# Seven-product matmuls in a two-layer encoder: feed-forward chunks in groups of 6, 6 and 10, with the output products of two groups inside the chain

## The chip, the cores and the metric

One core of one Trainium2 chip runs the whole program. The metric is the device time of one execution in microseconds.

## The reference

One inference step of a two-layer encoder trunk over T = 544 columns (512 of a prompt and 32 of a sample), model width 1024, feed-forward width 2816. Each layer is a half feed-forward block, a mixer (retention and stick-breaking attention in the first layer, band attention and a state-space recurrence in the second), and another half feed-forward block. The change touches the four feed-forward blocks only:

```python
def swiglu(x, w_in, w_out):
    gate, up = jnp.split(x @ w_in, 2, axis=-1)
    return (jax.nn.silu(gate) * up) @ w_out

# each layer l
x = x + 0.5 * swiglu(rms_norm(x, norm_g[l, 0]), ffn_w_in[l, 0], ffn_w_out[l, 0])
...                                     # the mixer
x = x + 0.5 * swiglu(rms_norm(x, norm_g[l, 2]), ffn_w_in[l, 1], ffn_w_out[l, 1])
```

## The kernel before

Activations lie transposed: `x` and the normed `u` are 8 rows of chunks (128 partitions) by 544 columns, in halves of HT = 272 columns. Everything that TensorE multiplies is split into a high part rounded to fp32r and a low part with the remainder, and a product is high x high + high x low + low x high: three matmuls of 128x128 by 128x272. A weight pair (two row blocks of 128 outputs) comes by DMA from SyncE into one of two buffers `wraw`; the next load but one waits for the low part of the present pair (`w_split`).

A feed-forward block has 22 input pairs (gate row and up row of a chunk of the hidden width), which give the activation chunks `a`, and output pairs that add to `x`. In the kernel before the 22 chunks are two groups of GC = 11. The order is: input pairs of group 0, 4 output pairs with K = 11 chunks, input pairs of group 1, 4 output pairs again.

There are two forms of product. The ordinary one (`product`, matmul in L600) takes K x 3 x 2 matmuls for each row block, so 2 x 48 = 96 for an input pair with K = 8. The other (`sevens`, matmul in L661) takes a pair of row blocks as a 2 x 2 block product (the halves of K, the halves of the columns, two row blocks) with seven half-size products in place of eight: 7 x 4 x 3 = 84 matmuls. It needs sums of weight quarters (A11, S1, S2, A12, S3, A22, S4) and sums of activation quarters (`tt`: E1, E2 and two T's). The first two pairs of each block are ordinary (LEAD = 2), the other 20 are seven-product.

One seven-product pair is a period, and neighbouring periods are interleaved. TensorE's order is `one(p)`, `four(last)`, `three(last)`, `five(p)`, `six(p)`, `two(p)`, `seven(p)`, each 12 matmuls. The other engines work through fixed lists, in order:

- ACT (`seven_acts`): snapshot7 of last (L1712), high parts and copies of weight quarters, snapshot1 (L1703), gate of last = silu (L1716), high_s1 (L1682), snapshot2 (L1708), glu_high of last (L1722), high_s2 (L1688), high_a12 (L1672). Snapshots copy a PSUM bank, since the products are summed up in it; `four(last)` waits for snapshot7 of last.
- DVE (`seven_vecs`): c22 of last (L2264), sum1 of the next weights (L2219), c12 (L2259), sum2 (L2226), gate (L2270 or L2272 and L2273), sum3, low1, glu (L2279 and L2280), sum4 (L2237), glu_low (L2290), low2 (L2246), c11 (L2252).
- POOL (`seven_lows`): low parts (L502) of A12, S3, A11 of the next, A22, S4, and silu x rstd (L525). In ordinary pairs POOL makes high part (L565) and low part (L567).

Middle periods run in hardware loops (`periods`), the first and the last ones are written out. Before each block the sums of `u` are made by four DVE operations of 1088 columns (L2154 to L2162) with ACT high parts (L1622) and DVE low parts (L2166). Output products are added to `x` by DVE in `residual` (L2116).

Of the kernel before, what the change touches and what calls it, by code (L numbers as in the profile page):

```python
# [9 lines left out]

# [13 lines left out]
P = 128  # L24
# [8 lines left out]
G = 2  # L33
GC = FC // G
PAST = 256
QK = 4 * P
LEAD = 2
A11, S1, S2, A12, S3, A22, S4 = range(7)
X_BANK, V_BANK, F_BANK = [4, 0], 2, [3, 1]
A21_BANK, S1_BANK, S2_BANK = 5, 6, 7  # L40
# [67 lines left out]
def trunk(nc, ins, outs, ret_cdec):  # L108
    with ExitStack() as ctx:
# [6 lines left out]
        def sb(name, shape, dt=F32):  # L116
# [9 lines left out]
        a = sb("a", [GC, 2, T], F32R)  # L126
        w_at = at[0]
        wh = sb("wh", [2, 2 * GC * P], F32R)
        wl = place("wl", [2, 2 * GC * P], F32R, w_at + 4 * GC * P)
        wraw = sb("wraw", [2, 2 * GC * P])  # L130
# [10 lines left out]
        tg = sb("tg", [2, T])  # L141
# [3 lines left out]
        tab_at = at[0]  # L145
        bt = sb("bt", [SB_H, 512])
        tab = place("tab", [NTAB], F32, tab_at)
        free_at = at[0]

        tt = place("tt", [4, 2, 4, HT], F32R, tab_at)  # L150
        w0, w1, w2 = w_at, w_at + 8 * GC * P, tab_at + 64 * T
        ws = [[place(f"ws{b}{part}", [QK], F32R, off) for part, off in enumerate(offs)] for b, offs in enumerate((
            (w0, w0 + 4 * QK), (w0 + 8 * QK, w0 + 12 * QK), (w0 + 16 * QK, w2),
            (w1, w1 + 4 * QK), (w1 + 8 * QK, w1 + 12 * QK), (w1 + 16 * QK, w2 + 4 * QK),
            (w2 + 8 * QK, w2 + 12 * QK)))]
        xg = place("xg", [DC, T], F32, a_at + 5 * 8 * T)
        e1 = place("e1", [4, HT], F32, a_at + 5 * 8 * T + 4 * DC * T)
        e2 = place("e2", [4, HT], F32, a_at + 5 * 8 * T + 4 * DC * T + 16 * HT)
        s34 = place("s34", [2, QK], F32, sq_at)
# [112 lines left out]
        def t_of(i):  # L272

            return (e1[:], e2[:], xg[:, 0:4, HT:T], xg[:, 4:8, 0:HT])[i]


# [63 lines left out]
        early_done, a12_done, s2_done, s3_done = sem("early_done"), sem("a12_done"), sem("s2_done"), sem("s3_done")  # L340
# [3 lines left out]

        stages = []
        for f in range(2):
            stages += [(ins["wf_in"][f, 0], GC, DC), (ins["wf_out"][f, 0], DC // 2, GC),
                       (ins["wf_in"][f, 1], GC, DC), (ins["wf_out"][f, 1], DC // 2, GC)]
            if f == 0:
                stages += [(ins["w_ab"], 12, DC), (ins["w_abo"][0], DC // 2, DC // 2),  # L350
                           (ins["w_abo"][1], DC // 2, DC // 2)]
        for f in range(2, 4):
            stages += [(ins["wf_in"][f, 0], GC, DC), (ins["wf_out"][f, 0], DC // 2, GC),
                       (ins["wf_in"][f, 1], GC, DC), (ins["wf_out"][f, 1], DC // 2, GC)]
# [8 lines left out]
        FFN_STAGE = [0, 7, 11, 19]  # L363
        IN_STAGES = [st + d for st in FFN_STAGE for d in (0, 2)]


        SEVEN = {}
        whole = {}
        made, plain = 0, 0
        for n, (arr, count, K) in enumerate(stages):  # L370
            whole[n] = plain
            if n in IN_STAGES:
                lead = LEAD if n in FFN_STAGE else 0
                SEVEN[n] = (lead, count - lead, made)
                made += count - lead
                plain += lead
            else:
                plain += count
        AB_IN, AB_RET, AB_OUT, CD_V, CD_IN, CD_SSD, CD_OUT = 4, 5, 6, 15, 16, 17, 18
# [22 lines left out]

        def nth(base, j):

            it, c = j
            return base + c if it is None else 2 * it + (base + c)

        def here(j, k):

            return j[0] is None and j[1] == k  # L410

        def of(per, k, base, j):

            it, c = j
            n = per * (base + c - 1) + k
            return n if it is None else 2 * per * it + n

        def loads(first, j):

            it, c = j  # L420
            n = (first + c) // 2 + 1
            return 16 * n if it is None else 16 * (it + n)

        def next_(j):
            return j[0], j[1] + 1

        def last_(j):
            return j[0], j[1] - 1

        def periods(eng, n, body):  # L430

            body((None, 0))
            with eng.Fori(0, (n - 2) // 2) as it:
                body((it, 1))
                body((it, 2))
            for j in range(1 + 2 * ((n - 2) // 2), n - 1):
                body((None, j))
# [16 lines left out]
        def _(sp):  # L454
            for n, (arr, count, K) in enumerate(stages):
# [10 lines left out]
                if n == 0:  # L466
# [8 lines left out]
                    with sp.Fori(1, count // 2) as it:  # L475
                        for j in range(2):
                            load_after(2 * it + j, j)
                    load_after(count - 1, (count - 1) % 2)
# [8 lines left out]
        def _(pool):  # L487
# [3 lines left out]
            def seven_lows(n):  # L491

                first, c0, c1, _, _ = STAGE[n]
                lead, sevens, q0 = SEVEN[n]
                first, c0, c1 = first + lead, c0 + lead, c1 + lead

                def raw(j, quarter):
                    par_ = (first + j[1]) % 2
                    return wraw[:, par_, quarter * QK:(quarter + 1) * QK]

                def low(b, src):
                    return nc.gpsimd.tensor_tensor(ws[b][1][:], src, ws[b][0][:].bitcast(F32), ALU.subtract)  # L502

                def low_a11(j):
                    pool.wait_ge(raw_loaded[(first + j[1]) % 2], loads(first, j))
                    pool.wait_ge(near_high, of(4, 1, q0 + 1, j))
                    low(A11, raw(j, 0)).then_inc(w_split[0], 1)

                def period(j):
                    end = here(j, sevens - 1)  # L510
                    pool.wait_ge(near_high, of(4, 4, q0 + 1, j))
                    low(A12, raw(j, 1)).then_inc(mix_split, 1)
                    pool.wait_ge(far_high, of(3, 1, q0 + 1, j))
                    low(S3, s34[:, 0, :]).then_inc(mix_split, 1)
                    if not end:
                        low_a11(next_(j))
                    pool.wait_ge(far_high, of(3, 2, q0 + 1, j))
                    pool.wait_ge(w_sum, of(4, 4, q0 + 1, j))
                    low(A22, raw(j, 3)).then_inc(w_split[1], 1)
                    pool.wait_ge(far_high, of(3, 3, q0 + 1, j))  # L520
                    low(S4, s34[:, 1, :]).then_inc(mix_split, 1)
                    if not here(j, 0):
                        pool.wait_ge(sil_done, nth(FC * (IN_STAGES.index(n) // 2) + GC * (IN_STAGES.index(n) % 2) + lead,
                                                   j))
                        nc.gpsimd.tensor_tensor(sil[:], sil[:], rstd[:], ALU.mult).then_inc(silr_ready, 1)  # L525

                low_a11((None, 0))
                periods(pool, sevens, period)
                period((None, sevens - 1))

            for n, (arr, count, K) in enumerate(stages):
                first, c0, c1, _, _ = STAGE[n]

                def split(i, par_, it, j, behind=False):
# [4 lines left out]
                    for s in range(2):  # L539
# [13 lines left out]
                        if behind and s == 0:  # L553
                            pool.wait_ge(early_done, 2 * behind)
                            pool.wait_ge(s2_done, behind)
                        elif behind:
                            pool.wait_ge(prod_done[0], c0)
# [11 lines left out]

                if n in SEVEN:  # L570
                    lead, sevens, q0 = SEVEN[n]
                    for i in range(lead):
                        split(i, (first + i) % 2, i // 2, i % 2)
                    seven_lows(n)
                elif n - 1 in SEVEN:
                    lead, sevens, q0 = SEVEN[n - 1]
                    for i in range(count):
                        split(i, (first + i) % 2, i // 2, i % 2, q0 + sevens if i == 0 else False)
                else:
# [8 lines left out]
        def _(pe):  # L588
            def product(s, c, K, act_t, ready, base, k0=0, mixes=None, b0=0, after=None, between=None, early=0):
# [4 lines left out]
                for k in range(K):  # L594
                    if ready is not None:
                        pe.wait_ge(ready, mixes[k] if mixes else base + k + 1)
                    for w, parts in ((wh, (0, 1)), (wl, (0,))):
                        for part in parts:
                            for half in range(2):
                                last = nc.tensor.matmul(  # L600
                                    bank(b0 + 2 * s + half, 0, HT), w[:, s, k * P:(k + 1) * P],
                                    act_t[:, k0 + k, part, half * HT:(half + 1) * HT],
# [5 lines left out]
            def half_product(s, c, K, act_t, half, b):  # L608
# [3 lines left out]
                for k in range(K):  # L612
                    for w, parts in ((wh, (0, 1)), (wl, (0,))):
                        for part in parts:
                            last = nc.tensor.matmul(  # L615
                                bank(b, 0, HT), w[:, s, k * P:(k + 1) * P],
                                act_t[:, k, part, half * HT:(half + 1) * HT],
# [14 lines left out]
            def run(stage, act_t, ready, base, lo=0, hi=None, body=None):  # L632
# [3 lines left out]
                if hi - lo == 1:  # L636
                    product(0, c0 + lo, K, act_t, ready, base)
# [2453 lines left out]
```

## Time and profile before

| | us |
|---|---|
| median of 3 runs | 2120.77 |
| range of the runs | 2118.54 to 2122.8 |
| profiled execution | 2124.04 |
| its span | 2122.1 |

| engine | busy us | share of the span | instructions |
|---|---|---|---|
| PE | 2054.1 | 97% | 16420 |
| PEld | 2007.9 | 95% | 16420 |
| DVE | 1201.2 | 57% | 1821 |
| ACT | 847.4 | 40% | 1563 |
| POOL | 1213.1 | 57% | 800 |

PE is TensorE's matmuls, PEld its weight loads (they overlap), DVE is VectorE, ACT ScalarE, POOL GpSimd. The granted clock of TensorE is 0.988 of full speed in the mean, and 1.00 in the steady stretches. In a timeline row the columns are start, length, engine, line of the code, operation, what it writes and reads, and in brackets how long the engine was idle before it and which instruction ended that. Matmul lengths overlap: a row "x12" of length 1.67 us is followed by the next 1.5 us after its start. Operations of DVE and ACT overlap their successor by some 0.1 us in the same way.

### The profile page before, as it was taken

Reading aid. Unit: us, or ns where it says so; the run is one execution under the profiler, and the core shown is the slowest. Engines: PE = TensorE matmul, PEld = TensorE weight load, DVE = VectorE, ACT = ScalarE, POOL = GpSimd, SP = SyncE. Lnnn points to the kernel's source line nnn. Section 1 sums busy time; section 2 is a strip of 40 time slices with the busy share of each in tenths; the row PEclk is TensorE's granted clock in tenths of the full one; section 3 lists DMA queues with packets and bytes.
Section 4 is the critical chain, followed back from the end, with each engine's and each line's share of the span. In section 5 each row is a group of like instructions: output and inputs, shape, how many; then the busy total and the mean of one; then the engine's idle time right before and its main releaser. Section 6 shows DMA issues by size and latency. Waiting matters only on the chain.

```text
span 2122.1 us, 42859 instructions
## 1 busy us (share of the span) xinstructions
PE 2054.1 (97%) x16420; PEld 2007.9 (95%) x16420; DVE 1201.2 (57%) x1821; ACT 847.4 (40%) x1563; POOL 1213.1 (57%) x800
## 2 busy tenths in 40 slices
PE   7999999999999899999989999999999989999998
PEld 7999999999889899999989999999998789999997
DVE  6651665525756762465676326664976676615643
ACT  6630661121574560364156216511432445504621
POOL 4764776554315575676557657755532256756763
PEclk9999999999999999999999999999999999999999
DMA  3331222222112232223122212332210222322231
GB/s 134 105 116 67 99 107 106 77 101 71 65 52 81 80 107 93 74 104 112 67 80 99 102 68 99 114 114 104 86 60 31 87 100 80 114 75 99 100 107 46
DMA packets 31516, 190.05 MB, mean 90 GB/s; under 512 B 3872, under 2 KB 6432, under 8 KB 12960
## 3 DMA queue, kind: packets, MB, share of 16 engines
q1 hardware_dynamic: 24192, 173.43, 23.1%
q10 hardware_dynamic: 7200, 14.89, 2.0%
q8 instruction: 87, 1.43, 0.3%
q14 instruction: 37, 0.30, 0.0%
HBM read 180.81 MB, written 7.50 MB: 89 GB/s over the span
## 4 chain that ended last, share of the span: by engine, by line
PE 85%; DVE 5%; issue 4%; ACT 4%; POOL 2%; DMA 1%; ACTq 0%; POOLq 0%; DVEq 0%; SPq 0%
PE ps L600 35%; PE ps L661 34%; PE ps L615 7%; POOL ws L502 1%; PE ps L750 1%; ACT xg L1608 1%; DMA wraw<-in_wf_in 1%; PE ps L1433 1%; PE ps L777 0%; PE ps L1479 0%; DVE e L2157 0%; DVE tg L2280 0%; PE ps L1459 0%; PE ps L1084 0%; PE ps L1395 0%
## 5 line engine op out<-in xcount | busy, mean ns | idle before, releaser
L661 PE MATMUL ps<-tt,ws 128*128 128x272 f32 x3840 | 524.3, 289 | 7.7 <-ACT snap L1712 3.8
L661 PEld LDWEIGHTS ps<-tt,ws 128*128 128x128 f32 x3840 | 498.8, 189 | 11.5 <-ACT snap L1712 4.7
L600 PE MATMUL ps<-a,wh 128*128 128x272 f32 x3028 | 504.3, 288 | 0.0
L565 POOL TENSOR_SCALAR wh<-wraw 128x1408 fp32r<-128x1408 f32 (+2 forms) x160 | 184.0, 1150 | 551.0 <-PE ps L600 313.0
L502 POOL TENSOR_TENSOR ws<-wraw,ws 128x512 fp32r<-128x512 f32 x240 | 309.2, 1304 | 303.5 <-ACT ws L1672 236.4
L600 PEld LDWEIGHTS ps<-a,wh 128*128 128x128 f32 x3028 | 427.2, 188 | 0.3 <-issue 0.3
L567 POOL TENSOR_TENSOR wl<-wraw,wh 128x1408 fp32r<-128x1408 f32 (+2 forms) x160 | 419.9, 2624 | 13.3
L661 PE MATMUL ps<-u,ws 128*128 128x272 f32 x2880 | 402.2, 289 | 13.6 <-DVE tg L2264 13.6
L661 PEld LDWEIGHTS ps<-u,ws 128*128 128x128 f32 x2880 | 377.5, 189 | 15.3 <-issue 15.3
L600 PE MATMUL ps<-a,wl 128*128 128x272 f32 x1514 | 312.9, 288 | 0.0
L2116 DVE SCALAR_TENSOR_TENSOR x<-ps,x 128x544 f32<-128x544 f32 x79 | 57.2, 723 | 328.0 <-PE ps L600 328.0
L600 PEld LDWEIGHTS ps<-a,wl 128*128 128x128 f32 x1514 | 238.0, 188 | 0.0
L600 PE MATMUL ps<-u,wh 128*128 128x272 f32 x1120 | 194.9, 297 | 25.1 <-DVE tg L2136 25.1
L502 POOL TENSOR_TENSOR ws<-s,ws 128x512 fp32r<-128x512 f32 x160 | 210.2, 1314 | 2.9 <-ACT ws L1699 2.4
L600 PEld LDWEIGHTS ps<-u,wh 128*128 128x128 f32 x1120 | 163.8, 194 | 27.3 <-issue 26.7
L615 PE MATMUL ps<-u,wh 128*128 128x272 f32 x704 | 138.3, 294 | 1.9 <-DVE bk_t L2731 0.9
L2086 DVE SCALAR_TENSOR_TENSOR u<-x,par,u 128x544 fp32r<-128x544 f32 x48 | 109.2, 2290 | 16.8 <-ACT u L1594 9.9
L600 PE MATMUL ps<-u,wl 128*128 128x272 f32 x560 | 118.1, 293 | 0.0
L615 PEld LDWEIGHTS ps<-u,wh 128*128 128x128 f32 x704 | 111.5, 190 | 5.5 <-DVE bk_t L2731 1.3
L2219 DVE TENSOR_TENSOR ps<-ps,wraw 128x512 f32<-128x512 f32 x80 | 55.9, 699 | 101.9 <-ACT ps L1657 92.1
L1657 ACT COPY ps<-wraw 128x512 f32<-128x512 f32 x80 | 47.4, 593 | 154.9 <-DMA wraw<-in_wf_in 154.9
L1594 ACT ACTIVATE u<-x,par 128x544 fp32r<-128x544 f32 x40 | 30.1, 752 | 191.8 <-DVE x L2116 191.8
(386 smaller groups left out, 2875.0 us busy)
## 6 DMA issues: line engine op xcount, KB each, us to landing
wraw<-in_wf_in SPq DMA_DIRECT2D x87, 1024.0 KB, 4.8
wraw<-in_wf_out SPq DMA_DIRECT2D x32, 1408.0 KB, 6.0
wraw<-in_w_ab SPq DMA_DIRECT2D x12, 1024.0 KB, 4.9
wraw<-in_w_cd SPq DMA_DIRECT2D x10, 1024.0 KB, 4.9
wraw<-in_w_abo SPq DMA_DIRECT2D x8, 512.0 KB, 3.6
wraw<-in_w_cdo SPq DMA_DIRECT2D x8, 512.0 KB, 3.7
bt<-in_bias ACTq DMA_DIRECT2D x1, 2048.0 KB, 8.3
wraw<-in_w_bv SPq DMA_DIRECT2D x2, 1024.0 KB, 4.8
```

Source lines behind the costliest of these rows:

```text
L502: return nc.gpsimd.tensor_tensor(ws[b][1][:], src, ws[b][0][:].bitcast(F32), ALU.subtract)
L565: nc.gpsimd.tensor_scalar(wh[:, s, to], raw, 1.0, 1.0, ALU.mult, ALU.mult).then_inc(w_high, 1)
L567: nc.gpsimd.tensor_tensor(wl[:, s, to], raw, wh[:, s, to].bitcast(F32), ALU.subtract).then_inc(w_split[s], 1)
L600: last = nc.tensor.matmul(bank(b0 + 2 * s + half, 0, HT), w[:, s, k * P:(k + 1) * P], act_t[:, k0 + k, part, half * HT:(half + 1) * HT], s ...
L615: last = nc.tensor.matmul(bank(b, 0, HT), w[:, s, k * P:(k + 1) * P], act_t[:, k, part, half * HT:(half + 1) * HT], start=(k == 0 and w is ...
L661: last = nc.tensor.matmul(bank(b, 0, HT), ws[weights][w][:, k * P:(k + 1) * P], moving, start=(start and k == 0 and w == 0 and part == 0), ...
L750: last = nc.tensor.matmul(bank(half, 0, HT), w[:, 0, k * P:(k + 1) * P], u[:, k, part, half * HT:(half + 1) * HT], start=(k == 0 and w is ...
L1594: nc.scalar.activation(u[:, m, 0, :], x[:, m, :], ACT.Identity, scale=par[:, P_NORM + 8 * n + m:P_NORM + 8 * n + m + 1]).then_inc(u_high, 1)
L1657: nc.scalar.copy(bank(A21_BANK), raw(j, 2)).then_inc(a21_in, 1)
L2086: V.scalar_tensor_tensor(u[:, m, 1, :], x[:, m, :], g, u[:, m, 0, :].bitcast(F32), ALU.mult, ALU.subtract).then_inc(u_ready, 1)
L2116: V.scalar_tensor_tensor(halves(x[:, m, :]), pair(b0 + 2 * s), factor, halves(x[:, m, :]), ALU.mult, ALU.add).then_inc(evac[s], 1)
L2219: V.tensor_tensor(bank(S1_BANK), bank(A21_BANK), raw(j, 3), ALU.add).then_inc(w_sum, 1)
```

## The change

The 22 chunks are three groups of 6, 6 and 10. All seven-product pairs of a block form one chain of 28 periods: 5 input pairs, the 4 output pairs of group 0 (K = 6), 6 input pairs, the 4 output pairs of group 1 (K = 6), 9 input pairs. The output pairs of groups 0 and 1 are computed with seven products, 7 x 3 x 3 = 63 matmuls each; only group 2 (K = 10) keeps ordinary output products. The host arranges the weights accordingly (`wf_in`, `wf_sevens`, `wf_out`).

The output periods need sums of activation quarters of `a`. They are made inside the chain whenever chunks 2k and 2k+1 (k = 0 to 5) are finished: four DVE operations (`t_sums`), two ACT copies (`t_highs`), a low part on POOL (`t_low`) and one on DVE (`t3_low`). `a` has 10 slots that are used again, `tg` gets a third row, and the sums `te` lie in slots of `a` that aren't in use yet. The sums of `u` before a block are made in four steps of two rows each. All loops over periods are written out.

```diff
-G = 2
-GC = FC // G
+GROUPS = [6, 6, 10]
+            for kind, g, i in ([("in", 0, i) for i in range(LEAD, 7)] + [("out", 0, i) for i in range(4)] +
+                               [("in", 1, i) for i in range(7, 13)] + [("out", 1, i) for i in range(4)] +
+                               [("in", 2, i) for i in range(13, FC)]):
...
 # POOL
+            def seven_lows(f):
+                def t_low(k):
+                    pool.wait_ge(t_high, 16 * f + 4 + 2 * k + 1)
+                    nc.gpsimd.tensor_tensor(th[:, k % 3, 0:3, 1, :], te[slot(2 * k + 2)][:, 0:3, :],
+                                            th[:, k % 3, 0:3, 0, :].bitcast(F32), ALU.subtract).then_inc(t_ready, 1)
...
+                for n, p in enumerate(seq):
+                    if n and due is not None:
+                        t_low(due)
+                        due = None
+                    last = seq[n - 1] if n else None
+                    period(last, p, seq[n + 1] if n + 1 < len(seq) else None)
+                    if last and last.kind == "in" and last.g < 2 and last.i < 12 and last.i % 2:
+                        due = last.i // 2
...
 # PE
+                for n, p in enumerate(seq[:-1]):
+                    one(p)
+                    if n:
+                        four(seq[n - 1])
+                        three(seq[n - 1])
+                    five(p)
+                    six(p)
+                    two(p)
+                    seven(p)
...
-                sevens(f, 0)
-                run_out(st + 1, FC * f)
-                sevens(f, 1)
+                sevens(f)
                 if f < 3:
-                    run_out(st + 3, FC * f + GC)
+                    run_out(st + 5, FC * f + 12)
...
 # ACT
+            def t_highs(f, k):
+
+                act.wait_ge(t_sum, 4 * tenth(f, k + 1))
+                nc.scalar.copy(th[:, k % 3, 0:3, 0, :], te[slot(2 * k + 2)][:, 0:3, :]).then_inc(t_high, 1)
+                nc.scalar.copy(a[:, slot(2 * k), 0, HT:T], te[slot(2 * k + 2)][:, T3, :]).then_inc(t_high, 1)
...
+                for n, p in enumerate(seq):
+                    last = seq[n - 1] if n else None
+                    next_ = seq[n + 1] if n + 1 < len(seq) else None
+                    if last:
+                        snapshot7(last)
+                    high_s3(p, last)
+                    snapshot1(p)
+                    if next_:
+                        high_a11(next_, p)
+                        a21(next_)
+                    high_a22(p)
+                    high_s4(p)
+                    if last and last.kind == "in":
+                        gate(last)
+                    if next_:
+                        high_s1(next_, p)
+                    snapshot2(p)
+                    i = last.i if last else LEAD - 1
+                    if not last or last.kind == "in":
+                        glu_high(f, i)
+                    if next_:
+                        high_s2(next_, p)
+                    if (not last or last.kind == "in") and i < 12 and i % 2:
+                        t_highs(f, i // 2)
+                    if next_:
+                        high_a12(next_, p)
...
 # DVE
+            def t_sums(t, rows, e):
+
+                b11, b12, b21, b22 = quads(rows)
+                V.tensor_tensor(e[:, T3, :], b22, b12, ALU.subtract).then_inc(t_sum, 1)
+                V.tensor_tensor(e[:, E1, :], b11, b12, ALU.subtract).then_inc(t_sum, 1)
+                dve.wait_ge(t_sum, 4 * t + 2)
+                V.scalar_tensor_tensor(e[:, E2, :], e[:, E1, :], -1.0, b22, ALU.mult, ALU.subtract).then_inc(t_sum, 1)
+                dve.wait_ge(t_sum, 4 * t + 3)
+                V.scalar_tensor_tensor(e[:, T4, :], e[:, E2, :], -1.0, b21, ALU.mult, ALU.subtract).then_inc(t_sum, 1)
...
+                    if last:
+                        first_row(last)
+                    if next_:
+                        sum3(next_)
+                        low1(next_)
+                    if due is not None:
+                        t3_low(f, due)
+                        due = None
+                    if last:
+                        second_row(last)
+                    if next_:
+                        sum4(next_)
+                    i = last.i if last else LEAD - 1
+                    if not last or last.kind == "in":
+                        glu_low(f, i)
+                        if i < 12 and i % 2:
+                            dve.wait_ge(glu_done, FC * f + i + 1)
+                            due = i // 2
+                            t_sums(tenth(f, due), tg[:, 1:3, :], te[slot(2 * due + 2)])
+                    if next_:
+                        low2(next_)
+                    c11(p)
```

`first_row` and `second_row` stand for gate and glu in an input period; in an output period they add the products of the two row blocks to `x` (two operations of 272 columns, or one of 544).

## Rows read from the trace of the kernel before

**Rows 1.** The page: the span, and part 1, busy time by engine.
```profile
span 2122.1 us, 42859 instructions
PE 2054.1 (97%) x16420; PEld 2007.9 (95%) x16420; DVE 1201.2 (57%) x1821; ACT 847.4 (40%) x1563; POOL 1213.1 (57%) x800
```

**Rows 2.** The chain of waits in order of time: start us, us, what.
```profile
145.39 66.31 PE ps L600 x528
...
220.99 99.70 PE ps L661 x791
```

**Rows 3.** Busy time by engine (instructions), clock, DMA, in one stretch of block 0.
```profile
231.50:316.00 84.50, 84.50 (x674) 84.50 (x673) 57.39 (x111) 53.28 (x105) 61.60 (x49) 1.00 0.29 104
```

**Rows 4.** Timeline of PE, one steady period: `five` and `six`; `four`.
```profile
255.79 3.17 PE L661 MATMUL ps<-tt,ws 128*128 128x272 f32 x24
...
263.33 1.68 PE L661 MATMUL ps<-tt,ws 128*128 128x272 f32 x12
```

**Rows 5.** Timeline of ACT in the same period: silu, glu_high, third snapshot.
```profile
257.76 0.66 ACT L1716 ACTIVATE sil<-tg 128x544 f32<-128x544 f32 x1 [1.09 <-DVE tg L2273]
...
260.88 0.65 ACT L1722 CAST a<-tg 128x544 f32 x1 [1.50 <-DVE tg L2280]
...
262.43 0.39 ACT L1712 COPY snap<-ps 128x272 f32<-128x272 f32 x1
```

**Rows 6.** Timeline of DVE in the same period: c12, then glu.
```profile
255.99 0.45 DVE L2259 TENSOR_TENSOR ps<-ps,snap 128x272 f32<-128x272 f32 x1 [0.80 <-PE ps L661]
...
259.95 0.44 DVE L2279 TENSOR_TENSOR tg<-ps,sil 128x272 f32<-128x272 f32 x1 [0.34 <-POOL sil L525]
260.31 0.43 DVE L2280 TENSOR_TENSOR tg<-tg,sil 128x272 f32<-128x272 f32 x1
```

**Rows 7.** Timeline of POOL in the same period.
```profile
258.49 1.37 POOL L525 TENSOR_TENSOR sil<-sil,rstd 128x544 f32<-128x544 f32 x1 [0.30 <-ACT sil L1716]
262.61 1.29 POOL L502 TENSOR_TENSOR ws<-wraw,ws 128x512 fp32r<-128x512 f32 x1 [2.75 <-ACT ws L1672]
```

**Rows 8.** Timeline of PE where chains end (two) and begin (two).
```profile
140.22 1.74 PE L661 MATMUL ps<-tt,ws 128*128 128x272 f32 x12 [0.18 <-issue]
143.65 1.74 PE L661 MATMUL ps<-u,ws 128*128 128x272 f32 x12 [1.69 <-DVE tg L2264]
...
220.99 1.77 PE L661 MATMUL ps<-tt,ws 128*128 128x272 f32 x12 [0.29 <-ACT snap L1712]
...
719.11 1.78 PE L661 MATMUL ps<-tt,ws 128*128 128x272 f32 x12 [0.31 <-ACT snap L1712]
```

**Rows 9.** Timeline of POOL and DVE, periods that are written out.
```profile
138.95 3.28 POOL L567 TENSOR_TENSOR wl<-wraw,wh 128x1408 fp32r<-128x1408 f32 x1
...
139.87 2.94 DVE L2290 TENSOR_TENSOR a<-tg,a 128x544 fp32r<-128x544 f32 x1 [0.71 <-ACT a L1722]
...
313.11 0.43 DVE L2280 TENSOR_TENSOR tg<-tg,sil 128x272 f32<-128x272 f32 x1
...
314.90 0.68 DVE L2246 TENSOR_TENSOR ws<-ps,ws 128x512 fp32r<-128x512 f32 x1
...
718.28 0.69 DVE L2246 TENSOR_TENSOR ws<-ps,ws 128x512 fp32r<-128x512 f32 x1
```

**Rows 10.** Groups by line and form: busy us, mean ns, idle before, releaser.
```profile
L2290 DVE TENSOR_TENSOR a<-tg,a 128x544 f32 x56 | 40.6, 726 | 22.7 <-ACT a L1722 22.7
L2290 DVE TENSOR_TENSOR a<-tg,a 128x544 fp32r<-128x544 f32 x24 | 35.2, 1465 | 12.3 <-ACT a L1722 11.4
L567 POOL TENSOR_TENSOR wl<-wraw,wh 128x1024 fp32r<-128x1024 f32 x63 | 162.9, 2586 | 5.3
L1622 ACT CAST tt<-e 128x1088 fp32r<-128x1088 f32 x8 | 8.3, 1089 | 0.0
```

**Rows 11.** DMA issues: count, KB each, median us from issue to landing.
```profile
wraw<-in_wf_in SPq DMA_DIRECT2D x87, 1024.0 KB, 4.8
...
wraw<-in_w_abo SPq DMA_DIRECT2D x8, 512.0 KB, 3.6
```

More of the change, by code:

```diff
@@ L11 @@
+from collections import namedtuple
 from contextlib import ExitStack
@@ L32 @@
 FC = FF // P
-G = 2
-GC = FC // G
+GROUPS = [6, 6, 10]
+GK = 10
 PAST = 256
-QK = 4 * P
 LEAD = 2
+SEVENS = 20 + 8
+TILES7 = 10
+E1, E2, T4, T3 = range(4)
 A11, S1, S2, A12, S3, A22, S4 = range(7)
 X_BANK, V_BANK, F_BANK = [4, 0], 2, [3, 1]
+Period = namedtuple("Period", "c q kind i K g b")
 A21_BANK, S1_BANK, S2_BANK = 5, 6, 7
@@ L401, in trunk @@
         LAST = SB_H
[L403 to L437, printed above, removed]
         def pairs_loop(eng, n, body):
@@ L474, in _ @@
                     load(1, 1)
[L475 to L478, printed above, removed]
+                    for i in range(2, count):
+                        load_after(i, i % 2)
                 else:
@@ L588, in _, with product @@
         def _(pe):
-            def product(s, c, K, act_t, ready, base, k0=0, mixes=None, b0=0, after=None, between=None, early=0):
+            def product(s, c, K, act_t, ready, base, k0=0, mixes=None, b0=0, after=None, between=None, early=0, slots=None):
                 pe.wait_ge(w_split[s], c + 1)
@@ L729, in sevens @@
                 one(end)
-                four(last_(end))
-                three(last_(end))
+                four(seq[-2])
+                three(seq[-2])
                 six(end)
@@ L832, in last_rows @@
                 _, c0, c1, count, K = STAGE[stage]
+                slots = [slot(12 + k) for k in range(K)]
                 run_out(stage, base, count - 1)
-                product(0, c0 + count - 1, K, a, act_ready, base)
+                product(0, c0 + count - 1, K, a, act_ready, base, slots=slots)
                 c = c1 + count - 1
@@ L1627, in ffn, with t_high_u @@
-                glu_high(0)
-                seven_acts(f, 0, lambda: gate(1), lambda: glu_high(1))
-                seven_acts(f, 1)
+                def t_high_u(i):
+                    act.wait_ge(t_sum, 4 * (TILES7 * f + i + 1))
+                    nc.scalar.copy(tt[:, i, :, 0, :], te[5 + i % 2][:]).then_inc(t_high, 1)
+                t_high_u(0)
+                t_high_u(1)
+                gate(0)
+                t_high_u(2)
+                t_high_u(3)
+                glu_high(f, 0)
@@ L2292, in period @@
-                def period(j, behind=None):
-                    start, end = here(j, 0), here(j, count - 1)
-                    if not start:
-                        c22(last_(j))
-                    if not end:
-                        sum1(next_(j))
-                    if not start:
-                        c12(last_(j))
-                    if not end:
-                        sum2(next_(j))
-                    if not start:
-                        gate(last_(j))
-                    if not end:
-                        sum3(next_(j))
-                        low1(next_(j))
-                    if not start:
-                        glu(last_(j))
-                    if not end:
-                        sum4(next_(j))
-                    if not start:
-                        glu_low(last_(j))
-                    elif behind:
-                        behind()
-                    if not end:
-                        low2(next_(j))
-                    c11(j)
@@ L2319, in sums @@
-                def sums():
-                    j = (None, 0)
-                    sum1(j)
-                    sum2(j)
-                    sum3(j)
-                    sum4(j)
-                def lows():
-                    j = (None, 0)
-                    low1(j)
-                    low2(j)
-                def rest(behind):
-                    periods(dve, count, lambda j: period(j, behind))
-                    j = (None, count - 1)
-                    period(j)
-                    c22(j)
-                    c12(j)
-                    gate(j)
-                    dve.wait_ge(sil_done, done + count)
-                    V.tensor_tensor(sil[:], sil[:], rstd[:], ALU.mult).then_inc(silr_ready, 1)
-                    glu(j)
-                    glu_low(j)
@@ L2345, in _ @@
+                end = seq[-1]
+                c22(end)
+                c12(end)
+                first_row(end)
+                dve.wait_ge(sil_done, FC * (f + 1))
+                V.tensor_tensor(sil[:], sil[:], rstd[:], ALU.mult).then_inc(silr_ready, 1)
+                second_row(end)
+                glu_low(f, end.i)
             V.memset(ones[:], 1.0).then_inc(ones_ready, 1)
```

796 lines of the change are left out of this document (399 added, 397 removed).

## The prediction

> **What bounds the kernel now.** I read the page first. TensorE is busy for 97% of the span [rows 1], nearly all of it in matmuls of one shape, 128x272, whose cost in a row is the thing to know. The chain of waits gives it: a group of output products, 528 matmuls, takes 66.31 us, 0.1256 us each, and a run of seven-product work gives 99.70 / 791 = 0.126 us [rows 2]. I use 0.1257 us. Then I looked at a steady stretch of eight seven-product periods: in 84.5 us PE has no idle at all, while DVE is busy 57.4, ACT 53.3 and POOL 61.6 us [rows 3]. So a period of 84 matmuls lasts 10.56 us, and the other engines have a third of it free. By share, there is room for more work on all three.
>
> Busy shares don't say where in the period that room lies. So I laid one period out engine by engine, counting from t0 = 255.79, the end of `three` of the row pair before (PE's order is one, four, three, five, six, two, seven). `four` of the present pair starts at t0+7.54 and may not start before the third snapshot (L1712), which ends at t0+7.03 [rows 4, 5]. The way there is one chain over all engines: `three` ends, DVE c12 t0+0.20, sum2, gate; ACT silu t0+1.97; POOL silu x rstd t0+2.70 to 4.07; DVE glu t0+4.16; ACT glu_high t0+5.09; then high_s2, high_a12 and the snapshot, which stand behind it in ACT's order [rows 5 to 7]. The snapshot is 0.5 us early. **The slack of this kernel is 0.5 us per period, not three.**
>
> **Matmuls removed.** An output group of 11 chunks is 4 x 2 x 11 x 6 = 528 matmuls, two per block are 1056. After: two groups of 6 chunks as four periods of 7 x 3 x 3 = 63 (252 each), and one of 10 in the old form, 480; together 984. 72 fewer per block, 288 in all: 288 x 0.1257 = **-36.2 us**, on PE, which is the path.
>
> **Boundaries removed.** Where a chain of periods ends and ordinary output products begin, PE waits 1.69 + 0.18 us and restarts slowly, about 2.0 us [rows 8]. The cause is visible: glu_low took 2.94 us instead of 0.73, while POOL ran a 3.28 us split of output weights [rows 9, 10]. The next chain's start costs about 0.4 us more (0.29 us of idle before its first `four` and the restart) [rows 8]. One such pair per block goes (the one at the end of the chain stays): 4 x 2.4 = **-10 us**. Gains: 46 us.
>
> **What is added.** For each pair of finished chunks 0/1 to 10/11 the Strassen-like sums of the activations are now made inside the chain: six times a block, 24 times in all, four DVE operations of 272 columns, two ACT copies (816 and 272 columns), one POOL low part of 816 and one DVE low part of 272. By busy time that is 1.5 + 1.1 + 2.0 + 0.4 us, under 5% of the room. But the order matters. In the period in which an odd chunk is finished ("odd period") DVE's order is glu_low, t_sums, low2; ACT's is glu_high, high_s2, **t_highs, high_a12, snapshot7**. t_highs waits for t_sums, t_sums stand behind glu_low, glu_low waits for glu_high, and snapshot7, for which PE's `four` waits, is queued behind t_highs on ACT. The step goes in series into the chain that has 0.5 us of slack.
>
> *Odd period.* Unrolled code is a little quicker: glu_low ends 1.79 us after the second glu operation starts [rows 9], that is at t0+4.52+1.79 = 6.31. t_sums: one operation overlapped at 0.36 and three at their full 0.43, since two of them wait for the one before [rows 6]: 1.64, done at 7.95. The ACT copy of 816 lies between 0.65 (544 columns) and 1.09 us (1088) [rows 5, 10]: 0.87; the next copy starts at 8.8, high_a12 at 9.1, the snapshot at 9.6 and it ends at 10.0. `four` starts at 10.05 instead of 7.54: 2.5 us, and 0.1 for a restart (1.77 instead of 1.67 us for 12 matmuls) [rows 8]: **2.6 us**. Five per block. The first of a block is anchored by the weight sums: there glu_low ended at 718.2 [rows 9], the same steps bring the snapshot to 721.9, and `four`, which started at 719.11 [rows 8], moves by **2.8 us**.
>
> *The period after it.* POOL's low part of the sums (816 columns; 512 take 1.29 and 1024 2.6 us [rows 7, 10], so about 2.0) is first in its order and starts only at t0+8.9. Five low parts of 1.25 us follow, so S4's ends at 17.15, which is 4.0 us after the next t0 (13.1), and silu x rstd ends at 5.4 instead of 4.07. DVE's added low part (t3_low) reads two SBUF operands just then and may collide with POOL, 0 to 0.4 us. The snapshot comes 1.3 to 1.7 us later than 6.9: stall 0.8 to 1.2, with the restart **1.1 us**, four per block.
>
> *An input period that runs into an output one.* `one` is only 9 matmuls, so `four` is due at 5 x 1.13 = 5.65; POOL's parts of 384 columns are 0.3 us shorter each and silu is hardly late; high_s2 and high_a12 take 0.4 each: snapshot ends at 6.7, stall **1.2 us**, twice per block.
>
> Per block 2.8 + 5 x 2.6 + 4 x 1.1 + 2 x 1.2 = 22.6; times 4: **+90 us**.
>
> **Costed at nothing.** Output periods (7.92 us): POOL 5 x 1.0, ACT 8 x 0.42 + 3 x 0.28, DVE 6 x 0.47 + 3 x 0.35 + 2 x 0.7 = 5.3 us; no silu, no glu_high in the chain, so the snapshot is ready at about 5.1 of 5.65. If that cover fails by 1 us, 32 periods cost 32 us. Weight loads: a period is shorter by 2.6 us, the load of 768 KB takes between 3.6 us (512 KB) and 4.8 us (1024 KB) [rows 11] and is issued at about t0+0.95; landed at 5.3 for a use at 6.2, under 0.4 us to spare. The block's start: four small t_sums in place of large ones, more instructions (+1.7 us) but started 1.6 us earlier, since they no longer wait for all eight scaled rows; nothing either way, -1 to +1 us a block. The loops written out in full: the first and the last periods of each chain already are, and the chain of waits has both in the same 0.126 us a matmul [rows 2]; between -2 and +5 us for all, taken as 0.
>
> A rule of the Trainium skill bears on this. The row first: glu_low took 0.73 us in the loop, 1.47 us on average outside it, and 2.94 us where POOL was splitting weights [rows 9, 10]. "SBUF — State Buffer", section "SBUF: two separate sides", says that a VectorE operation with two SBUF inputs and a GpSimd operation exclude each other for the whole instruction. By that rule, with which the trace agrees, t3_low waits for a low part or holds up the silu product in each of 24 periods, and the time would be about 5 us above the sum below.
>
> **Sum.** The profiled execution took 2124.0 us (span 2122.1), 3.3 above the median of 2120.8. 2124.0 - 36.2 - 10 + 90 = 2168; against the median 2120.8 + 44 = **2165 us**.
>
> **Rivals.**
> (A) Forecast: the sums stand in series in ACT's order. 0.65.
> (B) Faster: the sums vanish in the room that the busy shares show. For: a third of each engine is idle [rows 3]. Against: the order above. Then 2120.8 - 46 = 2075 us. It decides by the price of one step of sums (odd period and the one after): 46 / 24 = 1.9 us breaks even, I have 3.8. 0.10.
> (C) Only the odd periods stall, POOL's part being hidden: 4 x (2.8 + 13) = 63, time 2138 us. For: POOL has 2.7 us idle before each high_a12; against: it gets its input only when that idle is over. 0.12.
> (D) Worse: DVE and POOL exclude each other more often, in t_sums too, or output periods don't fit (the saved matmuls then bring nothing, and the change does not do what it says). Odd 3.2, after it 2.2, into output 2: 4 x 32 = 128, time 2203 us; with late output periods more. 0.10.
> (E) Stalls of just 46 us, no change: 0.03.
>
> **How the numbers follow.** Slower holds A, C and D, 0.87; B is faster, 0.10; the rest within 0.2% (4 us, about what a measurement of this kernel can tell), 0.03. The range leaves out B and the far side of D. Bounds of the stalls: 2.2 + 0.5 + 0.7 per kind gives 66 us (2141), the upper one 2203; with C: **2128 to 2203**.
>
> **What would show it.** PE matmuls 288 fewer. PE idle before `four` in odd periods of 2.5 us, released by the snapshot of ACT, 24 times, and about 1 us in the period after, 24 times; t_highs on ACT waiting for DVE. In output periods no idle at all, 7.9 us each. The wait of 1.7 us at chain ends 4 times instead of 8. Wrong would be: PE without gaps in odd periods (B), or gaps in output periods (D), or PE waiting for a weight load.

## The result, and the profile after

| | before | after |
|---|---|---|
| median us | 2120.92 | 2184.22 |
| range of the runs | 2118.54 to 2122.8 | 2179.51 to 2188.8 |
| span of the profiled execution | 2122.1 | 2182.2 |
| mean granted clock | 0.988 | 0.976 |

The changed kernel is slower: ratio 1.0299, 95% interval 1.0275 to 1.0323, 63 us. The page of after, its span and part 1 (they answer to [rows 1]):

```profile
span 2182.2 us, 42099 instructions
...
PE 2045.4 (94%) x16132; PEld 1991.6 (91%) x16132; DVE 1385.2 (63%) x2357; ACT 1018.3 (47%) x1963; POOL 1258.0 (58%) x924
```

The 288 matmuls are gone (16420 to 16132). PE's busy time fell by only 8.7 us, and its idle time (span less busy) doubled from 68.0 to 136.8 us. No engine is near its limit: DVE rose from 57 to 63%, POOL from 57 to 58%. PE's waits in after, by releaser (us in total, times, longest), say where the idle time is:

```profile
PE ps L691 <- ACT snap L1737: 58.1, 28, 2.7
PE ps L602 <- DVE tg L2152: 29.9, 4, 8.6
PE ps L691 <- issue: 22.3, 12, 4.3
PE ps L691 <- DVE tg L2297: 5.5, 4, 1.4
```

L1737 is the third snapshot, L1712 in the kernel before. PE's timeline in block 0 (the rows with idle time before them) shows the pattern:

```profile
60.47 2.86 PE L691 MATMUL ps<-tt,ws 128*128 128x272 f32 x12 [4.27 <-issue]
85.88 1.75 PE L691 MATMUL ps<-tt,ws 128*128 128x272 f32 x12 [2.59 <-ACT snap L1737]
97.53 1.74 PE L691 MATMUL ps<-tt,ws 128*128 128x272 f32 x12 [0.63 <-ACT snap L1737]
110.63 2.02 PE L691 MATMUL ps<-tt,ws 128*128 128x272 f32 x12 [2.70 <-ACT snap L1737]
121.98 1.36 PE L691 MATMUL ps<-th,ws 128*128 128x272 f32 x9 [0.61 <-issue]
169.20 2.47 PE L691 MATMUL ps<-tt,ws 128*128 128x272 f32 x12 [2.57 <-ACT snap L1737]
```

Every row is a `four`. In the period in which an odd chunk is finished the wait is 2.6 to 2.7 us (4.27 in the block's first one); in the period after it 0.63 us or nothing; in the first output period it is 0.59 to 0.70. ("issue" stands where the profile names no releaser; in both such rows here the third snapshot ended 0.1 us before.) Between 123 and 155 us, in the output periods, there is none. The boundary wait, which stood eight times [rows 8], is left four times (5.5 us in sum). Here is one odd period on ACT and DVE (t0, the end of `three`, is 184.35), and the period after it on POOL (its t0 is 197.71):

```profile
189.38 0.65 ACT L1659 CAST a<-tg 128x544 fp32r<-128x544 f32 x1 [1.43 <-DVE tg L2329]
189.99 0.59 ACT L1701 CAST ws<-ps 128x512 fp32r<-128x512 f32 x1
192.48 0.87 ACT L1664 CAST th<-te 128x816 fp32r<-128x816 f32 x1 [1.91 <-DVE te L2209]
193.26 0.41 ACT L1665 CAST a<-te 128x272 fp32r<-128x272 f32 x1
193.58 0.61 ACT L1708 CAST ws<-wraw 128x512 fp32r<-128x512 f32 x1
194.10 0.38 ACT L1737 COPY snap<-ps 128x272 f32<-128x272 f32 x1
```

```profile
190.71 0.43 DVE L2204 TENSOR_TENSOR te<-tg 128x272 f32<-128x272 f32 x1
191.06 0.43 DVE L2205 TENSOR_TENSOR te<-tg 128x272 f32<-128x272 f32 x1
191.53 0.44 DVE L2207 SCALAR_TENSOR_TENSOR te<-te,tg 128x272 f32<-128x272 f32 x1
192.00 0.44 DVE L2209 SCALAR_TENSOR_TENSOR te<-te,tg 128x272 f32<-128x272 f32 x1
```

```profile
193.43 1.95 POOL L507 TENSOR_TENSOR th<-te,th 128x816 fp32r<-128x816 f32 x1 [5.00 <-ACT th L1664]
...
200.34 1.29 POOL L498 TENSOR_TENSOR ws<-s,ws 128x512 fp32r<-128x512 f32 x1
201.58 1.59 POOL L524 TENSOR_TENSOR sil<-sil,rstd 128x544 f32<-128x544 f32 x1
```

The snapshot could have been taken soon after t0+6.0, when `seven` was over. It is taken at t0+9.75, because ACT stands 1.91 us before L1664 and waits for DVE's sums. POOL, idle for 5.00 us before, gets its input only then, and its silu product ends at 203.17, t0+5.46.

### The profile page after: what moved, and what is told of

It is laid out like the page before. It is cut to its first block, busy times and chain, and to the rows that moved or that the text cites. A ratio compares the mean times of both kernels' runs of the same rounds, so it can differ in the third digit from the quotient of the medians.

```text
span 2182.2 us, 42099 instructions
## 1 busy us (share of the span) xinstructions
PE 2045.4 (94%) x16132; PEld 1991.6 (91%) x16132; DVE 1385.2 (63%) x2357; ACT 1018.3 (47%) x1963; POOL 1258.0 (58%) x924
## 4 chain that ended last, share of the span: by engine, by line
PE 73%; DVE 9%; POOL 8%; ACT 4%; issue 4%; DMA 0%; DVEq 0%; ACTq 0%; POOLq 0%; SPq 0%
PE ps L691 37%; PE ps L602 22%; PE ps L617 7%; POOL ws L498 5%; POOL sil L524 2%; PE ps L766 1%; DVE a L2222 1%; DVE tg L2329 1%; ACT a L1659 1%; POOL th L507 1%; DVE te L2204 1%; DVE te L2207 1%; DVE te L2209 1%; DVE te L2205 1%; ACT ws L1708 1%
## 5 line engine op out<-in xcount | busy, mean ns | idle before, releaser
L498 POOL TENSOR_TENSOR ws<-wraw,ws 128x512 fp32r<-128x512 f32 (+1 forms) x336 | 403.9, 1216 | 307.0 <-ACT ws L1708 250.7
L569 POOL TENSOR_SCALAR wh<-wraw 128x1024 fp32r<-128x1024 f32 (+2 forms) x128 | 133.8, 1045 | 441.6 <-PE ps L617 224.2
L571 POOL TENSOR_TENSOR wl<-wraw,wh 128x1024 fp32r<-128x1024 f32 (+2 forms) x128 | 305.4, 2386 | 10.7
L498 POOL TENSOR_TENSOR ws<-s,ws 128x512 fp32r<-128x512 f32 (+1 forms) x224 | 274.6, 1226 | 7.8 <-ACT ws L1723 6.4
L602 PE MATMUL ps<-a,wh 128*128 128x272 f32 x1496 | 249.4, 289 | 0.0
L602 PE MATMUL ps<-u,wh 128*128 128x272 f32 x1120 | 196.0, 298 | 29.9 <-DVE tg L2152 29.9
L602 PEld LDWEIGHTS ps<-a,wh 128*128 128x128 f32 x1496 | 211.0, 188 | 0.4 <-issue 0.3
L691 PE MATMUL ps<-a,ws 128*128 128x272 f32 x1152 | 158.1, 289 | 0.4
L602 PE MATMUL ps<-a,wl 128*128 128x272 f32 x748 | 154.5, 288 | 0.0
L691 PEld LDWEIGHTS ps<-a,ws 128*128 128x128 f32 x1152 | 149.4, 188 | 2.2 <-DVE a L2215 2.2
L691 PE MATMUL ps<-th,ws 128*128 128x272 f32 x864 | 120.2, 289 | 5.2 <-issue 5.2
```

Source lines behind the costliest of these rows:

```text
L498: return nc.gpsimd.tensor_tensor(wide(p, b, 1), src, wide(p, b, 0).bitcast(F32), ALU.subtract)
L569: nc.gpsimd.tensor_scalar(wh[:, s, to], raw, 1.0, 1.0, ALU.mult, ALU.mult).then_inc(w_high, 1)
L571: nc.gpsimd.tensor_tensor(wl[:, s, to], raw, wh[:, s, to].bitcast(F32), ALU.subtract).then_inc(w_split[s], 1)
L602: last = nc.tensor.matmul(bank(b0 + 2 * s + half, 0, HT), w[:, s, k * P:(k + 1) * P], act_t[:, slots[k] if slots else k0 + k, part, half * ...
L691: last = nc.tensor.matmul(bank(b, 0, HT), ws[weights][w][:, i * P:(i + 1) * P], moving[:, part], start=(start and i == 0 and w == 0 and pa ...
```

## The experiments

All changes are to the changed kernel.

**1. Without the sums of `a`.** `t_sums`, `t_highs`, `t_low`, `t3_low` and their waits are left out; the output periods read the sums of `u`.

```diff
-                            t_sums(tenth(f, due), tg[:, 1:3, :], te[slot(2 * due + 2)])
-                        t_highs(f, i // 2)
-                        t_low(due)
-                        lo, hi, sums = slot(6 * p.g + 2 * i), slot(6 * p.g + 2 * i + 1), th[:, i]
+                        lo, hi, sums = slot(6 * p.g + 2 * i), slot(6 * p.g + 2 * i + 1), tt[:, i]
```

> The changed kernel without the sums of the activations a (t_sums, t_highs, t_low, t3_low and their waits are left out; the output periods read the sums of u in their place, so the computation lacks the sums of a). Theory A (the sums stand in series in the chain that ends in the third snapshot): all 80 us of idle before four go, and with them most of the clock loss; the time is 2121 - 36 for the matmuls - 10 for the boundaries + 5 for the block starts, so 2080 us, plus or minus 6. Rival (the new grouping, the written-out loops or the K = 6 periods cost something themselves): above 2100 us, with idle inside output periods.

Measured: 2084.85 us, ratio to before 0.9826 (0.9810 to 0.9843), clock 0.987. Its page and PE's waits:

```profile
span 2083.1 us, 41883 instructions
...
PE 2016.5 (97%) x16132; PEld 1970.1 (95%) x16132; DVE 1334.1 (64%) x2237; ACT 993.1 (48%) x1915; POOL 1212.3 (58%) x900
```

```profile
PE ps L682 <- ACT snap L1727: 5.6, 8, 0.8
PE ps L682 <- DVE tg L2284: 5.5, 4, 1.4
PE ps L682 <- issue: 5.5, 4, 1.4
```

The sums cost 99.4 us (2184.2 - 2084.9), and the rest of the change gains 36. The span splits it: 99.1 = 70.2 of PE idle (136.8 against 66.6) and 28.9 of PE busy, at the same number of matmuls. That is within the expected 2080, plus or minus 6. The eight waits of 0.63 to 0.75 us in the first output periods stand here too, so they aren't the sums'. By the order of the lists they come of the period being shorter (63 matmuls) while silu and glu of the last input chunk still stand before its snapshot; no run tested that.

**2. ACT's order alone.** `t_highs` comes behind the snapshot.

```diff
                     if last:
                         snapshot7(last)
+                    if late is not None:
+                        t_highs(f, late)
+                        late = None
```

> Only ACT's order is changed: t_highs(k) comes one period later, right behind snapshot7, so that nothing of the sums stands before the snapshot. Theory A in its full form (the chain runs through POOL too, whose t_low is first in its order and waits for the same copies): the 2.6 us of the odd period go, but the silu product of the next period is later by as much, and the stall moves there (about 3 us in place of 0.63); the time stays at 2184 us, plus or minus 12. Rival (ACT's order alone is the cause): 20 x 2.6 us and some clock go, 2110 us.

Measured: 2184.45 us, ratio 1.0298 (1.0280 to 1.0315), the same as the change. PE's waits:

```profile
PE ps L691 <- DVE tg L2332: 52.7, 24, 2.2
PE ps L691 <- DVE tg L2301: 15.9, 28, 1.4
PE ps L691 <- ACT snap L1737: 7.3, 13, 0.6
```

The time is what the full form of the theory expected. The wait left the snapshot and went to DVE's glu (L2332) of the next period, and glu waited for POOL's silu product:

```profile
203.91 0.44 DVE L2332 TENSOR_TENSOR tg<-ps,sil 128x272 f32<-128x272 f32 x1 [2.56 <-POOL sil L524]
```

Why that product is late is read from POOL's order: `t_low` stands ahead of five low parts and waits for `t_highs`. ACT's order was where the stall showed, not all of its cause.

**3. ACT and POOL moved, for four of six sums.**

```diff
                     period(last, p, seq[n + 1] if n + 1 < len(seq) else None)
+                    if n and due is not None:       # k = 0, 1, 3, 4; k = 2, 5 stay ahead of period
+                        t_low(due)
+                        due = None
```

> For four of the six sums of a block (k = 0, 1, 3, 4, which are not used at once) both t_highs on ACT and t_low on POOL come later: t_highs behind a21 of the next period, t_low behind silu x rstd. The other two (k = 2, 5) stay. Theory A: in these four the odd stall falls from 2.6 (4.3 in the first) to about 0.4 us (DVE's c22 is still behind t_sums) and the next to about 0.3; per block 4 x 0.7 + 2 x 3.3 = 9.4 us in place of 20, so 43 us less, and 10 to 18 us of clock less: 2125 us, plus or minus 12. Rival (the added work itself loads the engines, wherever it stands): above 2165 us.

Measured: 2188.84 us, ratio 1.0321 (1.0304 to 1.0338): a miss of 64 us, and a number that the rival (the work itself, wherever it stands) had for itself; experiment 4 tells the two apart. PE's wait had moved once more, to `three` (16 times, 2.3 to 2.4 us), which waits for DVE's c22, and the next `four` waited up to 1.04 us. One such wait on PE, and the timelines of DVE and POOL in that period:

```profile
193.07 2.34 PE L694 MATMUL ps<-u,ws 128*128 128x272 f32 x12 [2.41 <-DVE tg L2307]
```

```profile
187.96 0.44 DVE L2214 TENSOR_TENSOR te<-tg 128x272 f32<-128x272 f32 x1
188.31 0.44 DVE L2215 TENSOR_TENSOR te<-tg 128x272 f32<-128x272 f32 x1
188.78 1.42 DVE L2217 SCALAR_TENSOR_TENSOR te<-te,tg 128x272 f32<-128x272 f32 x1
190.23 1.40 DVE L2219 SCALAR_TENSOR_TENSOR te<-te,tg 128x272 f32<-128x272 f32 x1
```

```profile
188.42 1.49 POOL L498 TENSOR_TENSOR ws<-wraw,ws 128x512 fp32r<-128x512 f32 x1 [2.74 <-ACT ws L1711]
189.86 1.47 POOL L498 TENSOR_TENSOR ws<-s,ws 128x512 fp32r<-128x512 f32 x1
191.29 1.47 POOL L498 TENSOR_TENSOR ws<-wraw,ws 128x512 fp32r<-128x512 f32 x1
```

Now that high_a12 came early, POOL's low parts began at 188.42, in the middle of `t_sums`. Two operations on 272 columns of SBUF took 1.42 and 1.40 us in place of 0.44, each until 0.3 us after the end of a POOL operation (189.91 and 191.33), and POOL's took 1.47 to 1.49 in place of 1.29. The sums took 3.7 us instead of 1.7. In the change itself POOL was idle at that moment, because it was waiting for the sums: the stall had kept the two apart.

**4. The same, POOL held back until the sums are done.** It tells the overlap from the load.

```diff
+                    if n and due is not None:
+                        pool.wait_ge(t_sum, 4 * tenth(f, due + 1))
                     period(last, p, seq[n + 1] if n + 1 < len(seq) else None)
```

> As the kernel with t_highs and t_low moved (2189 us), but POOL waits with the weights' low parts until DVE's t_sums of the period are done. Theory L (in the moved version t_sums took 3.6 us in place of 1.7, and the idle went to three, since POOL's low parts now ran at the same time, and a DVE operation with two SBUF inputs and a POOL operation exclude each other): t_sums take 1.7 us again, the wait before three falls from 2.4 to about 0.4 us, POOL is 0.7 us late, 1.1 us of it before the next four; per block 4 x 1.7 + 2 x 3.3 = 13.4 us in place of 20, and some clock: 2150 us, plus or minus 12. Rival (the load of DVE and POOL, not the overlap): holding POOL back makes it later still, 2195 us or more.

Measured: 2157.78 us, ratio 1.0173 (1.0156 to 1.0190), clock 0.985, within the expected 2150, plus or minus 12. One added wait on POOL makes the kernel of experiment 3 31 us faster; in the profiled executions PE's idle time fell by 16.1 us and its busy time, for the same matmuls, by 13.1. The same stretch on DVE and POOL, and PE's waits there:

```profile
185.66 0.44 DVE L2219 SCALAR_TENSOR_TENSOR te<-te,tg 128x272 f32<-128x272 f32 x1
186.14 0.44 DVE L2221 SCALAR_TENSOR_TENSOR te<-te,tg 128x272 f32<-128x272 f32 x1
...
193.43 1.16 DVE L2227 TENSOR_TENSOR a<-te,a 128x272 fp32r<-128x272 f32 x1
...
194.86 1.85 DVE L2341 TENSOR_TENSOR tg<-tg,sil 128x272 f32<-128x272 f32 x1
```

```profile
192.92 1.37 POOL L524 TENSOR_TENSOR sil<-sil,rstd 128x544 f32<-128x544 f32 x1
194.25 2.16 POOL L507 TENSOR_TENSOR th<-te,th 128x816 fp32r<-128x816 f32 x1
```

```profile
188.03 1.75 PE L696 MATMUL ps<-u,ws 128*128 128x272 f32 x12 [0.47 <-POOL ws L498]
198.88 1.75 PE L696 MATMUL ps<-tt,ws 128*128 128x272 f32 x12 [1.58 <-ACT snap L1742]
```

The sums are back at 0.44 us an operation and the wait before `three` is 0.47 instead of 2.4. What is left, 1.58 us in the next period, has the same mark: `t3_low` (L2227) took 1.16 us beside the silu product, and glu's second operation (L2341) 1.85 us instead of 0.43 beside `t_low`. The kernel is still 37 us behind the one before.

**5. Sums made longer.** Two more DVE operations of 272 columns at the head of each `t_sums` (their results are overwritten).

```diff
+                if t % TILES7 >= 4:
+                    V.tensor_tensor(e[:, E2, :], b22, b12, ALU.subtract)
+                    V.tensor_tensor(e[:, T4, :], b22, b12, ALU.subtract)
```

> The changed kernel with two more operations of 272 columns on DVE at the head of each t_sums inside the chain (their results are overwritten), 0.70 us longer, 24 times. Theory A (t_sums stand in series before the snapshot): the odd stalls grow by 0.70 us each, 17 us in all, 2201 us. Rival (they lie in slack, what delays the snapshot is something else): 2184 us, plus or minus 4.

Measured: 2212.71 us, ratio 1.0432 (1.0415 to 1.0450), clock 0.968: 28.5 us more, not 17, so the direction was right and the size was not. Two of the rows:

```profile
199.93 3.06 PE L691 MATMUL ps<-tt,ws 128*128 128x272 f32 x12 [3.29 <-ACT snap L1737]
226.89 3.06 PE L691 MATMUL ps<-tt,ws 128*128 128x272 f32 x12 [3.42 <-ACT snap L1737]
```

The wait grew by the expected 0.70 us (2.58 to 3.29), in series. But the twelve matmuls behind it took 3.06 us instead of 1.75 here, and more than 1.8 us behind 21 of the 24 waits, where the changed kernel has 12 of 24. In the profiled executions idle rose by 14.1 and PE's busy time by 11.9 us.

**6. Without POOL's `t_low`.** The products read the high part twice; the low part of three of the four sums is left out.

```diff
-                        t_low(due)
+                            moving = th[:, i, what, 0:1]
```

> The changed kernel without POOL's t_low (left out: the low part of three of the four sums of a; the products read the high part twice). Theory A: the odd periods keep their 2.6 us, as POOL has no part in them; the stalls of 0.63 and 0.65 us in the periods after them (16 times) go, 10 us, so 2174 us, with some clock at most 8 us less. Rival (POOL's added low part is what fills the chain): the odd stalls go too, below 2140 us.

Measured: 2177.81 us, ratio 1.0260 (1.0243 to 1.0277). The waits for the snapshot are 20 (52.9 us) instead of 28: the odd ones stay, the eight of 0.63 go, as expected. The gain is 6.4 us instead of 10, since the eight waits in the first output periods stay: experiment 1 had shown that they aren't the sums'.

**7. DVE drains the block's first product earlier.**

```diff
-                t_low_u(0)
                 scaled(0, c0 + 1, tg[:, 0, :])
+                t_low_u(0)
```

> In the changed kernel DVE drains the first product of a block before, not after, the first low part of the sums of u, so that TensorE starts its second pair 1.2 us earlier at the four block starts. Theory A (the first snapshot of the chain is anchored in DVE's list, not in TensorE): the 1.2 us are given back in the first odd stall, 2184 us, plus or minus 2. Rival (the start is on the path): 4 x 1.2 = 5 us less, 2179 us.

Measured: 2183.47 us, ratio 1.0286 (1.0268 to 1.0303). The number is the expected one, but not for the expected reason. The waits at the block starts fell from 29.9 to 25.2 us, and the first `four` of a block came about 1.5 us earlier, so the gain was not given back in the first stall (4.46 us here, 4.27 before):

```profile
58.95 3.06 PE L691 MATMUL ps<-tt,ws 128*128 128x272 f32 x12 [4.46 <-issue]
```

PE's idle time fell by 5.5 us in the profiled execution. Its busy time rose by 5.2 for the same matmuls, since more of them ran slowly behind a wait (17 of 24 places instead of 12). Whether the earlier start brings that about wasn't tested.

**8. The waits filled with matmuls.** They read `u` and write unused columns of the bank that `one` is about to write; nobody reads the results.

```diff
+                        if q.kind == "in" and q.i % 2 == 0 and q.i <= 12:
+                            for _ in range(36 if q is seq[0] else 20):
+                                nc.tensor.matmul(bank(X_BANK[p.b], HT, 512), u[:, 0, 0, 0:P], u[:, 1, 0, 0:512 - HT],
+                                                 start=True, stop=True, skip_group_check=True)
```

> The changed kernel with 20 idle-filling matmuls of 240 columns (36 in the first odd period of a block) put before the first product of the period in which TensorE will wait, into unused columns of its own bank; their results are read by nobody. Theory C (part of the loss is the clock that falls after the 2.6 and 4.3 us of idle): the waits are filled, the granted clock returns to 0.988, and the time falls by about 20 us to 2164 us. Rival (the clock has no part, the longer busy time of PE is a restart cost of each wait): no gain, or a loss where the filling is longer than the wait: 2184 to 2195 us.

Measured: 2171.26 us, ratio 1.0237 (1.0220 to 1.0254), clock 0.991. A program with 544 more matmuls is 13 us faster, two thirds of the 20 expected. Its timeline of PE:

```profile
188.24 2.40 PE L707 MATMUL ps<-u 128*128 128x240 f32 x20
190.49 1.66 PE L691 MATMUL ps<-u,ws 128*128 128x272 f32 x12
192.59 1.75 PE L691 MATMUL ps<-tt,ws 128*128 128x272 f32 x12 [0.44 <-ACT snap L1743]
```

Of the wait 2.25 us are filled and 0.44 are left, and the matmuls behind it run at full speed, here and behind all 24 of these waits. An estimate: 544 matmuls at 0.1125 us (2.25 / 20) are 61 us of PE's 2084.6 busy; the other 2023 are 22 less than in the changed kernel, most of the 29.

## Why the prediction was right, and where it was not

**Direction, place and size** held: 2184 us lies in the range, 19 above the forecast of 2165. Point by point:

- *Slack of 0.5 us in a chain with a third of each engine idle*: right. It decided the case. Rival B (2075 us) is what the kernel would be without the sums (2085).
- *Matmuls and boundaries, -46 us*: right (PE busy 37.6 us less in experiment 1 than before, waits at chain ends 8.1 less). Experiment 1 should by that have been 2075, and was 2085. Three waits are longer there than before: at block starts 4.8 us (29.9 against 25.1, costed at nothing), since `t_low_u(0)` now stands ahead of `scaled`, as experiment 7 shows; at the first `four` of a block, 1.4 us in place of 0 to 0.75 (4.1 us, costed at nothing); and in the first output periods 5.6 us, which the sum has among the stalls. Against these 14.5 us stand 5.4 that the kernel before lost at one block start (a wait of 2.8 us and 24 slow matmuls behind it). In the first period high_s2 now waits 0.72 us for an ordinary product; that this is the whole of it wasn't tested.
- *Odd periods, 2.6 us*: right (2.57 to 2.72), each step within 0.2 us: sums done at t0+8.1 (7.95), snapshot's end t0+10.13 (10.0). That it is a series is shown by experiment 5. The first of a block was 4.27 to 4.30 instead of some 3.1, by the 1.1 us that the first `four` waits without sums too.
- *The period after, 1.1 us*: over-sized. It was 0.63 us in 8 of 16 and nothing in the others. POOL's part was exact (silu product done at t0+5.46, forecast 5.4), but glu_high of an even chunk copies 272 columns (0.42 us), not 544 (0.65), which I had missed. Where it was nothing, the matmuls before it had run at a lower clock and given the chain time: in experiment 8, where none ran slowly, all 16 periods show 0.59 to 0.65.
- *Input into output, 1.2 us*: half (0.59 to 0.70), and experiment 1 shows as much without the sums. The prediction booked it to them.
- *TensorE's clock*: the step that was missing. I took 0.1 us for a restart. In the changed kernel PE is busy 28.9 us longer than in experiment 1 for the same matmuls. The sums were forecast at 90 us of stalls and cost 99, but as 70 of idle and 29 of slower matmuls: two errors of opposite sign, so that the total lies so near is in part luck.
- *Output periods, weight loads, written-out loops at nothing*: right; PE has no idle between 123 and 155 us and no wait that the profile puts down to a weight load in the chains.
- *DVE against POOL*: in the forecast up to 0.4 us on one small operation, some 5 us above the sum. In the change as made it is small: the silu product beside `t3_low` took 1.59 instead of 1.36 us, which 24 times would be 5.5 us at most (an estimate). In experiment 3 it took all that the better order had gained.

Rival C (only the odd periods stall) holds for 8 of the 16 periods after an odd one, and for these only through the clock. Rival D fell: nothing in the sums or the output periods ran longer than computed.

## What to carry to other kernels

Lay one period out over all engines and look for the time between the arrival of what TensorE waits for and the moment it is due; that slack, 0.5 us here beside 3 us of idle per engine, is what a new step may cost. A step whose inputs come last in the period belongs behind everything that releases the bottleneck, in each engine's list, and moving it in one list only moves the wait. Before moving DVE work on SBUF, look at what POOL does at that time: a wait may be what keeps them apart.

## What the runs showed of the hardware

**Slower matmuls behind a wait.** In the changed kernel, twelve matmuls behind the 20 waits of 2.57 to 2.72 us took 1.75 us in 12 places and 1.88 to 3.05 in 8; behind the four of 4.27 to 4.30 us always 2.86 to 3.06. In experiment 5, behind 20 waits of 3.29 to 3.47 us, they took 1.75 in three places and 1.85 to 3.06 in the others; in experiment 4, behind 16 waits of some 1.6 us, never more than 1.75. The windows view has the granted clock of such stretches (busy time and instructions by engine, then the clock):

```profile
123.00:155.00 32.00, 32.00 (x257) 31.98 (x256) 23.19 (x49) 18.63 (x42) 20.87 (x20) 1.00 0.36 122
85.88:87.60 1.72, 1.72 (x14) 1.72 (x15) 0.33 (x1) 1.68 (x4) 1.72 (x2) 1.00 0.00 0
168.00:180.00 12.00, 10.80 (x74) 10.83 (x75) 6.36 (x13) 6.45 (x14) 9.53 (x7) 0.86 0.24 87
897.00:900.00 3.00, 3.00 (x13) 3.00 (x14) 0.85 (x2) 1.30 (x4) 3.00 (x4) 0.50 0.02 5
```

The first is without waits; the second lies behind the wait of 2.59 us at 85.88; the third holds the row at 169.20; the fourth lies behind a wait of 2.72 us. At 0.50 the clock is at its lower level, 1.2 GHz, at 1.00 at 2.4 GHz; in the third it is at the lower one for a part of the stretch. Filling the waits brought the mean from 0.976 to 0.991 and 13 us. Why one wait of 2.6 us is followed by slow matmuls and the next isn't, stays open.

**DVE and POOL on SBUF.** DVE operations of 272 columns with two SBUF operands took 1.16 to 1.85 us in place of 0.44 where a POOL operation had begun before them, and ended 0.3 us after it did (five such rows, in the timelines of experiments 3 and 4). With one operand in PSUM they kept their 0.43 to 0.69 us in the same stretch (L2270 at 191.55 in experiment 3, L2340 at 194.51 in experiment 4, while POOL ran). This agrees with the Trainium skill, "SBUF — State Buffer", section "SBUF: two separate sides", which has a DVE operation with two SBUF inputs and a GpSimd operation that reads SBUF exclude each other for the whole instruction.
